# Conditioned conv/PEER layer step: first modulation columns in quarter pairs under which the first dense group is multiplied, states transposed last, routing in mid-step

### What is the reference?

```python
mod = silu(c) @ w_mod + b_mod
sh1, sc1, g1, sh2, sc2, g2 = split(mod, 6)          # 6 x 2048 columns
u = x * (1 + sc1) + sh1
a_val, a_gate, b_gate, c_gate, h, gate_a, gate_b = split(u @ w_in)   # 7 x 2048 columns
glu = a_val * sigmoid(a_gate)
A = silu(layernorm(causal_dwconv31(state_a, glu) + conv_a_b)) @ w_a_out
B = (b_gate * causal_dwconv3(state_b, c_gate * h)) @ w_b_out
m = (sigmoid(gate_a) * A + sigmoid(gate_b) * B) @ w_o
x = layernorm(ALPHA * x + (1 + g1) * m)
u2 = x * (1 + sc2) + sh2
# PEER: per token and head, top 16 of 128 x 128 product keys choose 16 experts
q = u2 @ w_q;  s = q . sub_keys;  eid, g = top16(s1 + s2), softmax
x = layernorm(ALPHA * x + (1 + g2) * sum(g * gelu(u2 . peer_u[eid]) * peer_v[eid]))
```

### What does the change do?

**Loads.** SP now issues the rows of c, x, then the nine other parameter loads (the 31 rows of conv_a_w as 16 and 15), then units of w_in at once; the states follow the fourth of these, when x has been transposed, into the space of xRaw. The first eight groups of w_mod move to POOL's queue, into a ring of six units, each pair of which is freed together (`first_unit`, semaphore mod_pair); the order of the groups is now scale 0, shift 0, scale 1, shift 1 and so on (COLS_FIRST).

**Transposes.** TensorE turns c alone first, and ScalarE takes the silu from PSUM. The rounds of x and then of the parameters all use banks 0 to 3; the modulation uses banks 4 to 7. The states' four rounds come last, two ahead of and two behind the second half of dense group 0.

**Early units.** After each pair of groups a quarter of x can be modulated, and TensorE multiplies the two units of dense group 0 that need this quarter (`early_units`). ScalarE and VectorE get written-out orders of the same pieces. Group c = 0 thus runs among the modulation groups; the rest groups ride on c = 2 to 5 in the first round (REST_AT) instead of 0 to 3, and the scaling of xT moves into group 1.

**Routing.** `route(s + 1)` stands behind dot 8 in every step.

The diff, cut to its core:

```diff
+FRING = 6
+COLS_FIRST = [NG * which + k for k in range(NG) for which in (1, 0)]
+REST_AT = {c: r for r, c in enumerate([2, 3, 4, 5] + [NQ * g + q for g in range(1, NG) for q in range(4)])}
...
@@ SP
+            for src, r, n in [(c_prompt, R_C, 1), (c_sample, R_C + 1, DEC_B)]:
+                sp.dma_start(parRaw[r:r + n, :], src).then_inc(loaded_c, 16)
+            sp.dma_start(xRaw[:, :, :], x_prompt.rearrange("(t p) d -> p t d", p=P)).then_inc(loaded_x, 16)
+            sp.dma_start(xsRaw[:, :], x_sample).then_inc(loaded_x, 16)
+            rows = [(b_mod, R_MOD, 6), (conv_a_w[0:16, :], R_WA, 16), (conv_a_w[16:WA, :], R_WA + 16, WA - 16),
...
+            def load_states():
+                sp.wait_ge(turned, 4)
...
+                    if isinstance(g, int) and c == 0 and u == RING - 1:
+                        load_states()
...
@@ POOL
+            def first_unit(v):
+                col = COLS_FIRST[v // UNITS] * 512
+                k = 2 * (v % UNITS)
+                at_least(pool, mod_pair, (v - FRING) // 2 + 1)
+                pool.dma_start(modRing[v % FRING][:, :, :], w_mod_v[:, k:k + 2, col:col + 512])\
+                    .then_inc(mod_in[v % FRING], 16)
+            for v in range(FIRST * UNITS):
+                first_unit(v)
...
@@ PE
+            for g in range(NG):
+                at_least(pe, turned_out, g)
+                turn_round(g, 0, lambda n: [(xRaw[:, 0, cols(g, n)], 0), (xRaw[:, 1, cols(g, n)], P),
...
+            def mod_group(j):
+                bank = 4 + 2 * (j % 2)
...
+                at_least(pe, mod_copied, j - 1)
+                for p in range(UNITS // 2):
+                    for v in (UNITS * j + 2 * p, UNITS * j + 2 * p + 1):
+                        pe.wait_ge(mod_in[v % FRING], 16 * (v // FRING + 1))
+                    for kc in range(4 * p, 4 * p + 4):
...
+                    mm.then_inc(mod_pair, 1)
...
+            def early_units(k):
+                pe.wait_ge(act_lo, k + 1)
+                weight_unit(0, 0, 2 * k)
+                weight_unit(0, 0, 2 * k + 1)
+            mod_group(0)
+            mod_group(1)
+            mod_fold(0)
+            mod_group(2)
+            mod_fold(1)
+            mod_group(3)
+            mod_fold(2)
+            pe.wait_ge(turned_out, 8)
+            early_units(0)
+            mod_group(4)
+            mod_fold(3)
+            mod_group(5)
+            mod_fold(4)
+            early_units(1)
+            mod_group(6)
+            mod_fold(5)
+            mod_group(7)
+            mod_fold(6)
+            mod_fold(7)
+            pe.wait_ge(mod_out, FIRST)
+            pe.wait_ge(loaded_state, 32)
+            turn_states(0)
+            turn_states(1)
+            early_units(2)
+            early_units(3)
+            pe.wait_ge(turned_out, 10)
+            turn_states(2)
+            turn_states(3)
+            pe.wait_ge(turned_out, 12)
+            for c in range(1, NIN):
+                in_group(c)
...
@@ ACT
+            mod_copy(0)
+            weights(0, 0)
+            weights(0, 1)
+            mod_copy(1)
+            mod_copy(2)
+            mod_copy(3)
+            early_split(0)
...
+                        if c == 1 and u == 1:
+                            nc.scalar.activation(xT[:, :, :], xT[:, :, :], ACT.Copy, scale=ALPHA).then_inc(x_scaled, 1)
...
@@ DVE, step
                 chain.restart()
-                if more and not first:
-                    route(s + 1, 1 - par_)
                 for k in range(TOPK):
...
-                    if first and k == TOPK // 2:
-
-                        dve.wait_ge(scores_out, 2)
+                    if more and k == TOPK // 2:
+                        if first:
+                            dve.wait_ge(scores_out, 2)
                         route(s + 1, 1 - par_)
```

More of the change, by code:

```diff
@@ L41 @@
 REST = NMOD - FIRST
-MQ = 4
+FRING = 6
 MRING = 4
@@ L155, in hybrid_step @@
         sel = at("sel", M0 + 34432, [P, NMC])
-        modRing = at("modRing", 5 * R, [P, UNITS, 2, 512])
+        modRing = [at(f"modRing{k}", o, [P, 2, 512])
+                   for k, o in enumerate([4 * R + 4096 * i for i in range(4)] + [M0, M0 + 4096])]
         modZ = at("modZ", M0 + 13824, [P, 2, 512])
@@ L231, in hybrid_step @@
         mod_begun = sem("mod_begun")
-        mod_in = [sem(f"mod_in{k}") for k in range(UNITS)]
+        mod_in = [sem(f"mod_in{k}") for k in range(FRING)]
+        loaded_c = sem("loaded_c")
+        c_turned = sem("c_turned")
+        silu_ready = sem("silu_ready")
+        mod_pair = sem("mod_pair")
         mod_copied = sem("mod_copied")
@@ L402, in _ @@
             for g in range(NG):
-                for v in range(MQ * UNITS * g, MQ * UNITS * (g + 1)):
+                for v in range(4 * UNITS * g, 4 * UNITS * (g + 1)):
                     rest_unit(v)
@@ L472, in _ @@
         def _(pe):
[L473 to L480, removed]
+            pe.wait_ge(const_ready, 3)
+            pe.wait_ge(loaded_c, 32)
+            for k in range(NCH):
+                last = nc.tensor.transpose(ps[:, 4, 16 * k:16 * k + NMC], parRaw[0:NMC, k * P:(k + 1) * P],
+                                           ident[0:NMC, 0:NMC])
+            last.then_inc(c_turned, 1)
@@ L537, in _ @@
-            for c in range(2, FIRST):
-                mod_group(c, c % 2)
-                if c > 2:
-                    mod_fold(c - 1, (c - 1) % 2)
-            mod_fold(FIRST - 1, 1)
-            pe.wait_ge(mod_out, FIRST)
             def weight_unit(c, par_, u):
@@ L559, in weight_unit, with same_set, rest_units @@
                 mm.then_inc(mm_unit, 1)
-            def rest_units(r, p, set_):
-                m = FIRST + r
-                if p == 0:
-                    pe.wait_ge(mod_copied, m if r % MQ == 0 else m - 1)
+            def same_set(c, of):
+                return max((x for x in of if x < c and x % 2 == c % 2), default=None)
+            def rest_units(c, p):
+                r = REST_AT[c]
+                if p == 0 and (b := same_set(c, REST_AT)) is not None:
+                    pe.wait_ge(mod_copied, FIRST + REST_AT[b] + 1)
                 for v in (UNITS * r + 2 * p, UNITS * r + 2 * p + 1):
@@ L1195, in weights, with early_modulate @@
                                 ALU.subtract).then_inc(lo_ready, 1)
+            def early_modulate(k):
+                dve.wait_ge(mod_out, 2 * k + 2)
+                modulate(k, xT, SH1, SC1)
+            weights(0, 0)
+            weights(0, 1)
+            pre_mod(0)
+            pre_mod(1)
+            early_modulate(0)
+            pre_mod(2)
+            split_low_part(0, 0, ybT)
+            weights(0, 2)
+            weights(0, 3)
+            pre_mod(3)
+            early_modulate(1)
+            pre_mod(4)
+            split_low_part(0, 1, ybT)
+            weights(0, 4)
+            weights(0, 5)
+            pre_mod(5)
+            early_modulate(2)
+            pre_mod(6)
+            split_low_part(0, 2, ybT)
+            pre_mod(7)
+            early_modulate(3)
+            weights(0, 6)
+            split_low_part(0, 3, ybT)
+            weights(0, 7)
+            take_states(0)
+            take_states(1)
             def evacuate(g, q):
```

238 lines of the change are left out of this document (108 added, 130 removed).

### Where does the old version spend its time?

How to read it: one execution, slowest core, us unless ns; L and a number is a source line. 1 busy time by engine, 2 the same in 40 slices (tenths; PEclk the granted TensorE clock), 3 DMA queues, 4 the chain that set the end, 5 groups by cost and what they waited for, 6 DMA issues and landing times.

```text
span 2980.2 us, 37148 instructions
## 1 busy us (share of the span) xinstructions
PE 2458.9 (83%) x13780; PEld 1702.3 (57%) x13780; DVE 1717.2 (58%) x3151; ACT 649.8 (22%) x908; POOL 653.8 (22%) x734
## 2 busy tenths in 40 slices
PE   4859999999999899998857777777777777777777
PEld 2259999999999899987822222223223222222223
DVE  1035866858779655546575555555565655555541
ACT  0032333333332443336320111111011101111001
POOL 0011011010110000000133333334333333333431
PEclk9879999999999999998989999999999999999999
DMA  6958576686776554543689999999999899999996
GB/s 208 335 197 282 184 248 231 195 280 195 235 267 203 173 162 153 172 151 108 252 364 421 411 412 416 418 420 417 408 390 403 358 422 414 415 422 418 418 422 218
DMA packets 217686, 910.23 MB, mean 305 GB/s; under 512 B 18599, under 2 KB 18599, under 8 KB 142311
## 3 DMA queue, kind: packets, MB, share of 16 engines
q0 software_dynamic: 102560, 679.79, 56.7%
q1 hardware_dynamic: 114989, 228.54, 23.7%
HBM read 902.09 MB, written 7.86 MB: 305 GB/s over the span
## 4 chain that ended last, share of the span: by engine, by line
PE 49%; DMA 31%; DVE 12%; issue 5%; ACT 2%; POOL 0%; SPq 0%; DVEq 0%; POOLq 0%; ACTq 0%
DMA vRing<-in_peer_v,idxV 22%; PE ps L553 13%; PE ps L557 12%; PE ps L555 12%; PE ps L757 7%; DMA uRow<-in_peer_u,idxU 6%; DVE uRow L1573 4%; PE ps L573 2%; DMA modRing<-in_w_mod 2%; PE ps L484 1%; DMA xsRaw<-in_x_sample 1%; DVE acc L1237 1%; DMA raw<-in_w_in 1%; PE ps L510 1%; DVE onehot L1523 1%
## 5 line engine op out<-in xcount | busy, mean ns | idle before, releaser
L757 PE MATMUL ps<-vRing,diag 128*128 128x512 f32 x2304 | 1078.9, 614 | 371.5 <-DMA vRing<-in_peer_v,idxV 347.4
L757 PEld LDWEIGHTS ps<-vRing,diag 128*128 128x128 f32 x2304 | 426.2, 194 | 1022.3 <-issue 907.0
L1573 DVE SCALAR_TENSOR_TENSOR uRow<-uRow,ps 128x2048 f32<-128x2048 f32 x288 | 654.6, 2286 | 532.5 <-DMA uRow<-in_peer_u,idxU 518.2
L553 PE MATMUL ps<-actH,wH 128*128 128x288 f32 x2816 | 847.7, 301 | 44.9 <-DVE wL L1194 30.1
L555 PE MATMUL ps<-actL,wH 128*128 128x288 f32 x2816 | 834.7, 296 | 0.0
L557 PE MATMUL ps<-actH,wL 128*128 128x288 f32 x2816 | 831.8, 295 | 0.0
L1194 DVE TENSOR_TENSOR wL<-raw,wH 128x1024 fp32r<-128x1024 f32 x352 | 428.6, 1222 | 405.9 <-ACT wH L799 404.0
L553 PEld LDWEIGHTS ps<-actH,wH 128*128 128x128 f32 x2816 | 531.8, 189 | 61.1 <-issue 53.0
L799 ACT ACTIVATE wH<-raw 128x1024 fp32r<-128x1024 f32 x352 | 372.5, 1060 | 748.1 <-PE ps L557 704.2
L557 PEld LDWEIGHTS ps<-actH,wL 128*128 128x128 f32 x2816 | 534.1, 190 | 0.0
L555 PEld LDWEIGHTS ps<-actL,wH 128*128 128x128 f32 x2816 | 532.9, 189 | 0.1
(11 more groups left out here) (203 smaller groups left out, 874.8 us busy)
## 6 DMA issues: line engine op xcount, KB each, us to landing
raw<-in_w_in SPq DMA_DIRECT2D x224, 512.0 KB, 4.2
restRing<-in_w_mod POOLq DMA_DIRECT2D x128, 512.0 KB, 5.5
modRing<-in_w_mod SPq DMA_DIRECT2D x64, 512.0 KB, 9.5
raw<-in_w_b_out SPq DMA_DIRECT2D x32, 512.0 KB, 3.7
raw<-in_w_a_out SPq DMA_DIRECT2D x32, 512.0 KB, 3.6
raw<-in_w_o SPq DMA_DIRECT2D x32, 512.0 KB, 3.7
raw<-in_w_q SPq DMA_DIRECT2D x32, 512.0 KB, 3.8
uRow<-in_peer_u,idxU POOLq DMA_INDIRECT x288, 16.5
```

The source lines that it names most:

```text
L553: nc.tensor.matmul(out, wh, actH[:, kc, :], start=(kc == 0), stop=False, skip_group_check=True)
L757: mm = nc.tensor.matmul(ps[:, 4 + n, :], diag[:, k, :], vRing[:, k % 4, n * 512:(n + 1) * 512], start=(first and k == 0), stop=True, skip_ ...
L1573: V.scalar_tensor_tensor(out=row, in0=row, scalar=1.0, in1=ps[:, 0:4, :].rearrange("p b n -> p (b n)"), op0=ALU.mult, op1=ALU.mult, accum_ ...
```

### How fast was the old version?

| | |
|---|---|
| median of 3 runs | 2984.02 us (2980.42 to 2984.85) |
| profiled execution: its time, its span | 2982.0 us, 2980.2 us |
| mean granted TensorE clock | 0.967 of 2.4 GHz |
| busy PE, DVE, ACT, POOL | 2458.9, 1717.2, 649.8, 653.8 us |
| HBM read | 902.09 MB, 305 GB/s over the span |

### What did the forecast say?

Transfers were taken to bound the expert stage, TensorE most of the dense stage, neither the first slices. 2982.0 less 42.8 (start, first term) and 30 (routing) gave 2909.2, as a median 2911; range 2891 to 2943.

### What happened to the run time?

The kernel now needs 1.7% less time.

The changed kernel takes 2931.28 us (median of 4 runs, 2928.9 to 2935.95) where the kernel before takes 2982.45 beside it: ratio 0.9831, interval 0.9819 to 0.9843, a gain of 51 us. On another chip it was 2930.76 against 2981.2, ratio 0.9834 (0.982 to 0.9847). The forecast of 2911 is 20 us too low, inside its range. The profiled execution of after takes 2932.3 (span 2930.5).

The account below looks back on a forecast made before the run.

Parts of the forecast that it names:

- (1): Start, x's loads: moved forward in SP's queue, x lands at 14 us instead of 27.4.
- (2): Start, transposes: serial x rounds take 20.1 and parameter rounds 4.3, so first modulation matmul at 38.4, before 42.75.
- (3): Start, modulation stream: from 42, 58 units in 75.4, other transfers 5.7, standstills 11; it ends at 134.
- The pace: Modulation stream: 58 units at 1.3 each, 75.4, if bandwidth rules; the ring's loop, 2.8 a pair, would give 81.
- The standstills: Two early dense blocks in the stream: each 11.8 against 7.8 in flight; the stream stands 5.5, twice 11.
- (4): Work behind the stream's end: 34.5, so c = 1 begins at 168.5, in effect 170.2; before 217.0.
- Routing: Expert stage: routing in mid-step cuts its gather pause to 6.9; gain between 0 and 34.4, taken as 30.
- A: Rival: landing latency paces the modulation stream, 3.5 a pair, 26 more, some 8 given back; 2929 us, chance 0.14.
- B: Rival: in the expert stage the routing pause only moves, so the start's gain stands alone; 2941 us, chance 0.12.
- C: Rival, slower: the mid-step routing pause drains the u ring, 133 lost in 16 routings; 3040 us, chance 0.03.
- The rule on the clock: Skill's rule for TensorE: bursts parted by DMA waits begin throttled; cold price charged four times, 6.8.
- The rule on queues: Skill's rule on DMA issue: SP's path is generally faster than gpsimd's; by it, rival A holds.

Follow-up runs that it names:

- xbanks: The changed kernel with the x rounds of transposes on two bank sets in turn: 2927.58 us, ratio 0.9834 to the kernel before.
- after_again: The changed kernel itself, measured again on another chip: 2930.76 us, ratio 0.9834 to the kernel before.
- start_only: The changed kernel with the routing put back to the start of the step: 2958.46 us, ratio 0.9929 to the kernel before.
- route_twice: The changed kernel with every mid-step routing computed twice, lengthening the pause of the gathers: 3027.37 us, ratio 1.0167 to the kernel before.

### Why the prediction came out as it did

**(1) and (2) held.** x at 13.60 (14), x rounds 19.9 (20.1), first modulation matmul 37.6 (38.4). That the serial copies eat the rest is true of this mark (xbanks), but worth little: the states' transfer is then in the way. I charged the states at 399 GB/s, 5.1 us; they take 12.1. In the kernel before the same load took 19.6 from issue to landing, by a row of the DMA issues that I had not read.

**(3) failed, in both its parts, by 19.4 us.** The pace: the choice of 75.4 over 81 because "the ends are close". The price came from 2 us at 399 GB/s; the best stretch of 12 us or more of this stream shown here is 387, and with six slots 48 us ran at 363. At 1.3 a unit, 403 GB/s, the open stretches would have been shorter by 48 x (1 - 363/403) + 20 x (1 - 367/403) + 16 x (1 - 313/403) = 10.1. The chain shows the loop that I dismissed, at 2.70 a pair (I had 2.8), and a term that I had put at nothing: one fold in four pairs, 1.81 of TensorE, which makes it 2.96. How the 10.1 divides is not shown: the engines count as busy there (a share of 0.99), two more slots gave at most 10 GB/s from 44 to 92, and no run takes the folds out. The standstills: by 92 to 104 and 124 to 136 the engines lost 12 x (1 - 168/387) + 12 x (1 - 140/387) = 14.4, and four w_in units that I let pass for nothing in these gaps took another 5.4 of the stream's time: 19.8, where I had 11. The 10.1 and these 8.8 make 18.9 of the 19.4. The length was right (away for 11.4; I had 11.8), the cover was not: I counted six full units in flight, but when the last issue ahead of the block ends, at 89.27, only some 2.4 units are still to land (1.25 MB in POOL's queue until the next issue, a unit being 0.524), and from 96 to 100 the stream is dry. The stretch, then POOL's next issue with its idle time:

```profile
96.00:100.00 4.00, 4.00 (x35) 3.12 (x37) 0.00 (x0) 0.00 (x0) 0.00 (x0) 1.00 0.15 59
...
100.26 4.25 POOL L395 DMA_DIRECT2D modRing<-in_w_mod  x6 [10.99 <-PE ps L530]
```

The next issue is at 100.26, 11.0 later, and moves data some 2 after that: 11.0 + 2 - 2.4 x 1.35 = 9.8, half of the 19.8.

**(4) held.** 32.7 from the last modulation matmul to c = 1 (34.5). From 31.0 gained at c = 1, the 4.0 for the moved rest group and 1.7 for the cold start leave 25.3; at the first gather 20.6 are left, 21.7 in after_again, 23.4 in start_only. The stretch from the pause near 943 (968 before) to the first gather took between 452.8 and 456.7 us in all fourteen profiled executions, and in after the granted clock was 0.79 behind one pause where before had 1.00:

```profile
1200.00:1216.00 16.00, 15.37 (x95) 15.40 (x96) 12.52 (x13) 6.55 (x7) 0.00 (x0) 0.79 0.36 110
```

The two executions with the old start lie at the low end (452.8 and 453.0), the twelve with the new one between 452.9 and 456.7. So part of the difference is scatter; whether some 2 us of it come with the change is not shown.

**Routing held.** Gain 29.1 and 26.5 (30); mid-step pause 6.64 (6.9). At the change of tiles the pause is 11.67 (10.2, and "none over 11"), and the stretch round it loses 225 x (1 - 412/422) = 5.3 rather than 1; why more than the pause less 10 is not shown.

**The rivals.** A's time, 2929, is near the measured 2931, but by half its reason only: its pair of 3.5 took 2.96, a unit landed in a median of 5.9, not near 10, and the rest of the loss lies in standstills that A thought shortened. So A is right in its number largely by luck. The forecast itself was wrong in its first term: the 20.6 of the start lie outside 32 to 55, and 2931 outside the forecast's own 2895 to 2928; the range of 2891 to 2943 holds because it left room for A and B. B falls. C's mechanism exists (route_twice), at a price that the change does not pay.

**The rule on the clock.** In after, behind a wait of 4.79 to 47.68 and with waits of some 0.75 us between the next pairs, the granted clock from 48 to 58 was 0.50, the 1.2 GHz level, and a pair took 1.94, where the pair at 98.94, right behind the early block, took 1.04. The Trainium skill's "TensorE: Matmul & The Clock Gate", "HAM oscillation — how this bites in real kernels", agrees with this stretch as the prediction put it, though in the page's case the waits are longer than the work between them; it does not agree with the earlier trace rows, where 100 to 120 was at 1.00. Inside a loop of six slots the 0.9 a pair may count, but 48 to 58 moved 381 GB/s at the low clock, and no run here holds the clock up there, so how much of the 10.1 it is stays open.

**The rule on queues.** The Trainium skill's "DMA: Bandwidth & Descriptors", "Issuing engine by pattern", would have SyncE's path faster. Its time agrees weakly (some 5 us, intervals that overlap), its landing does not.

### What carries over to other kernels?

Work put under a stream is hidden only while the ring covers TensorE's absence, and the cover is what is still to land when the block starts (2.4 of six units here), not the whole ring. Single units and two more slots gained about the same here, each alone (0.9802 and 0.9807), and with the x rounds on two bank sets more together (0.9751). A bandwidth taken from a stretch of 2 us is no price for a stream: follow the chain once round the ring (pair, issue, landing, and whatever else stands between two pairs) and take the larger of the two. Work moved within a step has a window, from the pause that the rings can cover to the row at which the prefetch, four rows ahead here, asks for its result.

### What did the runs show of the hardware?

The states' load (rows of 8 KB on 120 partitions) moved under 200 GB/s at a DMA share of 0.89 to 1.00 in three places (32 to 44, 28 to 40, 96 to 108 us), 12.1 to 15.1 us from issue to landing for 2 MB, while x (2 MB on 128 partitions) took 9.2 beside the stream. What sets this apart was not tried.
